# Output projection and routing by token tiles, and a later place for the ring's last two loads

**Profile.** The page is one execution under the profiler, slowest core; times in us unless marked ns, Lnnn a source line. Parts: engine busy times, 40 slices in busy tenths (PEclk is TensorE's granted clock), DMA queues, the critical chain, the costliest instruction groups (busy, mean ns, idle before and its releaser), DMA issues.

```text
span 669.1 us, 9481 instructions
## 1 busy us (share of the span) xinstructions
PE 602.8 (90%) x3448; PEld 409.2 (61%) x3448; DVE 264.5 (40%) x579; ACT 211.2 (32%) x387; POOL 91.6 (14%) x145
## 2 busy tenths in 40 slices
PE   2699999999999999999999975999999988877885
PEld 1685888876767676778888653555545544444442
DVE  3733433266666656667733562111111111111116
ACT  5531432404444444364422550222212221111110
POOL 3100000000000000000000003233333432222200
PEclk9999999999999999989999985999989998889998
DMA  7792640012422155122379495999999999999956
GB/s 253 201 259 73 211 177 0 1 46 36 84 57 95 63 95 188 63 63 63 113 300 410 146 407 195 372 407 407 406 408 408 406 406 409 407 408 406 401 226 262
DMA packets 61661, 156.19 MB, mean 233 GB/s; under 512 B 10804, under 2 KB 23604, under 8 KB 61632
## 3 DMA queue, kind: packets, MB, share of 16 engines
q1 hardware_dynamic: 56096, 145.49, 59.4%
q0 software_dynamic: 4960, 8.23, 3.3%
q10 hardware_dynamic: 576, 2.10, 0.8%
HBM read 147.56 MB, written 16.27 MB: 245 GB/s over the span
## 4 chain that ended last, share of the span: by engine, by line
PE 64%; DMA 19%; DVE 5%; SPq 5%; issue 4%; ACT 3%; POOL 1%; POOLq 0%; DVEq 0%; ACTq 0%
PE ps L1371 39%; DMA w<-in_w 10%; DMA xg<-hn_rows,ixg 7%; PE ps L1657 5%; PE ps L1687 4%; SPq L495 4%; PE ps L1544 3%; PE ps L1472 2%; PE ps L1488 2%; PE ps L1640 2%; DMA xin<-in_x 1%; PE ps L1427 1%; ACT probs L791 1%; PE ps L1718 1%; PE ps L1455 1%
## 5 line engine op out<-in xcount | busy, mean ns | idle before, releaser
L1657 PE MATMUL ps<-w,xT 128*64 128x256 f32 x1024 | 126.7, 398 | 20.7 <-DMA w<-in_w 19.2
L1657 PEld LDWEIGHTS ps<-w,xT 128*64 128x64 f32 x1024 | 77.5, 143 | 76.5 <-issue 38.4
L1303 DVE SCALAR_TENSOR_TENSOR hh<-ps,gcol,ex 128x128 f32<-128x128 f32 x32 | 11.2, 351 | 143.7 <-ACT ex L921 143.7
L1687 PE MATMUL ps<-w2s,hhT 128*64 128x512 f32 x240 | 60.9, 630 | 0.0
L917 ACT ACTIVATE xT<-ps 128x512 f32<-128x512 f32 x32 | 19.1, 597 | 116.5 <-PE ps L1640 116.5
L617 POOL DMA_INDIRECT xg<-hn_rows,ixg x32 | 33.7, 1053 | 25.4 <-POOL ixg L614 25.4
L630 POOL DMA_INDIRECT y_rows<-ye,ixs x30 | 30.9, 1029 | 25.2 <-POOL ixs L627 23.1
L1306 DVE COPY hhT<-ps 128x128 f32<-128x128 f32 x32 | 9.3, 292 | 60.8 <-PE ps L1677 59.6
L1640 PE MATMUL ps<-cst,xg 128*128 128x128 f32 x128 | 23.5, 309 | 9.0 <-DMA xg<-hn_rows,ixg 8.8
L932 ACT ACTIVATE ye<-ps 128x512 f32<-128x512 f32 x30 | 17.9, 597 | 41.9 <-PE ps L1687 41.9
L791 ACT ACTIVATE probs<-sc,nmx 128x144 f32<-128x144 f32 (+3 forms) x32 | 18.1, 568 | 36.0 <-DVE nmx L1086 36.0
(11 more groups left out here) (293 smaller groups left out, 1168.9 us busy)
## 6 DMA issues: line engine op xcount, KB each, us to landing
w<-in_w SPq DMA_DIRECT2D x128, 512.0 KB, 15.6
w2s<-in_w SPq DMA_DIRECT2D x32, 1024.0 KB, 18.2
land_b<-in_w_in SPq DMA_DIRECT2D x4, 2048.0 KB, 18.8
land_s<-in_w_in SPq DMA_DIRECT2D x8, 1024.0 KB, 10.4
y_rows<-zero_rows SPq DMA_DIRECT2D x8, 512.0 KB, 6.7
land_e<-in_w_out SPq DMA_DIRECT2D x2, 2048.0 KB, 8.9
yfin<-y_rows SPq DMA_DIRECT2D x8, 512.0 KB, 7.5
nfb<-nf_rows SPq DMA_DIRECT2D x4, 528.0 KB, 4.4
```

The source lines that it names most:

```text
L1657: last = mm(ps[2 + b][CAP * fh:CAP * (fh + 1), 0:2 * P].rearrange("p (w f) -> p w f", w=2), held, w13[s][:, :, h, k:k + P], start=c == 0 a ...
L1687: last = mm(ps[6 + b][CAP * dh:CAP * (dh + 1), :], hhT[b][:, CAP * j:CAP * (j + 1)], w2s[s][:, j, 512 * dh:512 * (dh + 1)], start=j == 0, ...
```

**Timings so far.**

| | before |
|---|---|
| time, median of 3 runs | 671.71 us (671.49 to 672.34) |
| profiled execution: time, span | 670.95 us, 669.1 us |
| PE busy | 602.8 us (90%) |
| DVE busy | 264.5 us (40%) |
| ACT busy | 211.2 us (32%) |
| POOL busy | 91.6 us (14%) |
| DMA over the span | 156.19 MB, mean 233 GB/s |
| w<-in_w, 128 issues of 512 KB | 15.6 us from issue to landing (median) |
| hn_rows<-hn, 4 issues of 512 KB | 9.3 us from issue to landing (median) |
| xg<-hn_rows (gather), 32 issues | 6.1 us from issue to landing (median) |

**Computes.**

```python
merged = gates[:, :, 0] * y_attn + gates[:, :, 1] * y_pool
h = h + merged @ w_out[l]
hn = rmsnorm(h, norm_ffn_g[l]).reshape(B * L, D_MODEL)      # x * rsqrt(mean(x*x) + eps) * g
# hierarchical_moe(hn):
g_logits = (x2 @ w_group) + b_group
g_top, g_idx = lax.top_k(softmax(g_logits), 1)
e_logits = ((x2 @ w_router) + b_router).reshape(T, 4, 8)
e_sel = take_along_axis(e_logits, g_idx[:, :, None], axis=1)[:, 0]
e_top, e_idx = lax.top_k(softmax(e_sel), 2)
e_w = e_top / sum(e_top) * g_top
# every expert e: y += (silu(x2 @ w1[e]) * (x2 @ w3[e]) * combine[:, e]) @ w2[e]
h = h + y
```

**Change tried.** The projection takes token tiles 0 and 1 together, column half by column half, then tile 2 and tile 3 alone, and all split weights of it stay in SBUF. Between the products of tiles 2 and 3, TensorE transposes, routes and ranks the tiles that are ready. The transposes and logits work on rows before the norm: the gain is multiplied into the router's weights, the norm's factor is applied to the logits, and the rows stored to DRAM carry the factor but no gain; VectorE multiplies the gain in after the gather, in the copy that ScalarE did before. Logits come out with tokens on the partitions, so the fold through `lgT` is gone. Slot 3 of the ring, w1 and w3 of slot 4 and w2 of slot 5 are loaded after the projection; w1 and w3 of slot 5 and w2 of slot 4 when the first three gathers have landed. Two small loads of the gain are added at the start and the gain's broadcast load is gone.

```diff
+                    (gain_r[:, :], norm_ffn_g[0].rearrange("(k p) -> p k", p=P)),
+                    (gain_x[:, :, :], norm_ffn_g[0].rearrange("(h p c) -> p c h", h=2, c=4)),
...
-            sp.wait_ge(acc_done, 6 * NT)
-            for s in range(3, RING - 1):
-                load_expert(s, s)
-
-            sp.wait_ge(lg_done, NT)
-            load_up(RING - 1, RING - 1)
+            sp.wait_ge(acc_done, OUT0 + 2 * NT)
+            load_expert(3, 3)
+            load_up(4, 4)
+            load_down(5, 5)
+
+            for b in range(ROWS):
+                sp.wait_ge(ga[b], 16)
             sp.wait_ge(weights_in, 1)
-            sp.wait_ge(cnt_done, 1)
-            load_down(RING - 1, RING - 1)
+            load_up(5, 5)
+            sp.wait_ge(kept_ok, 1)
+            load_down(4, 4)
...
+            def normed_rows(i, g):
+
+                act.wait_ge(rstd_ok, 2 + g)
+                if i:
+                    act.wait_ge(st_hn2, 16 * i)
+                act.activation(hn2[:, :], h2[:, i, :], ACT.Copy, scale=rstd[:, i:i + 1]).then_inc(rt_ok, 1)
+                act.wait_ge(rt_ok, i + 1)
+                act.dma_start(hn2_rows[2 * P * i:2 * P * (i + 1), :].rearrange("(p h) d -> p (h d)", h=2),
+                              hn2[:, :]).then_inc(st_hn2, 16)
...
-            def x_ev(e, b):
-                act.wait_ge(t_done, e + 1)
-                act.activation(xT[b][:, :], ps[b][:, :], ACT.Copy).then_inc(t_ev, 1)
...
+            for n in range(4):
+                residual(n)
             norm_factors(0)
+            choose(0, 2)
+            residual(4)
+            residual(5)
             norm_factors(1)
+            ranks(0, 2, 0)
+            choose(2, 3)
+            residual(6)
+            ranks(2, 3, 1)
+            residual(7)
+            norm_factors(2)
+            choose(3, 4)
+            ranks(3, 4, 2)
...
+            def x_ev(e, b):
+                dve.wait_ge(t_done, e + 1)
+                tt(xT[b][:, :].rearrange("p (c h t) -> p c h t", c=4, h=2), ps[b][:, :].rearrange("p (c h t) -> p c h t", c=4, h=2),
+                   bc(gain_x[:, :, :].unsqueeze(3), [P, 4, 2, CAP]), ALU.mult).then_inc(t_ev, 1)
...
-            accumulate(N_MOV_B, (mgT, 0), 4, ready=lambda k: pe.wait_ge(mg_lo, k + 1))
-            accumulate(N_MOV_B + 4, (mgT, 0), 0)
...
+            for c in range(2):
+                for kp in range(4):
+                    pe.wait_ge(wout_lo, 4 * c + kp + 1)
+                    steps = [(k2, i) for k2 in range(2) for i in range(2)]
+                    for k2, i in steps if kp < 3 else sorted(steps, key=lambda step: step[1]):
+                        k = 2 * kp + k2
+                        if c == 0 and i == 0:
+                            pe.wait_ge(mg_lo, k + 1)
+                        last = out_step(i, c, k)
+                        if k == KD - 1:
+                            last.then_inc(acc_done, 1)
...
+            out_tile(2, 0, 2)
+            for half in range(2):
+                turn_tile(0, half)
+            out_tile(2, 2, 2)
+            for half in range(2):
+                turn_tile(1, half)
+            out_tile(2, 4, 2)
+            logits(0)
+            out_tile(2, 6, 2)
+            logits(1)
+            out_tile(2, 8, 8)
+            out_tile(3, 0, 3)
+            for half in range(2):
+                turn_tile(2, half)
+            out_tile(3, 3, 3)
+            logits(2)
+            out_tile(3, 6, 2)
+            pe.wait_ge(flat_ok, 1)
+            earlier(0, 2, 0)
+            out_tile(3, 8, 4)
+            turn_tile(3, 0)
+            row_table(0, 2, 0)
+            out_tile(3, 12, 4)
+            earlier(2, 3, 1)
+            turn_tile(3, 1)
+            logits(3)
+            row_table(2, 3, 1)
             keep_clock(3)
+            earlier(3, 4, 2)
```

More of the change, by code:

```diff
@@ L239, in program @@
     gates = sb("gates", [P, 2 * KD, SEQ], 162)
-    mgT = [sb(f"mgT_{n}", [P, KD, SEQ], 124 + 16 * h, F32R) for h, n in enumerate(("hi", "lo"))]
+    mgT = sb("mgT", [P, NT, 2, KD, P], 127.75, F32R)
+    wo_at = ((11, 66), (111.75, 50))
+    wo = [[sb(f"wo{c}{n}", [P, KD, 512], wo_at[c][h], F32R) for h, n in enumerate(("hi", "lo"))] for c in range(2)]
     mg = [sb(f"mg{b}", [P, SEQ], 27 + 4 * b) for b in range(2)]
@@ L245, in program @@
     h2 = sb("h2", [P, NT, D], 27)
[L246 to L250, removed]
+    h2T = [sb(f"h2T{b}", [P, KD, P], 127.75 + 4 * b) for b in range(2)]
+    hn2 = sb("hn2", [P, D], 135.75)
+    rank1 = sb("rank1", [P, 2 * NT, P], 43, F32R)
+    vals = sb("vals", [P, 2 * NT, 4, EXPERTS], 82, F32R)
+    vals_kept = sb("vals_kept", [P, 2 * NT, 4, EXPERTS], 58, F32R)
+    held_at, passing_at, early_at = [62], [139.75], [48]
     def place(at, end, name, shape, dt):
@@ L264, in route, with early @@
     def route(name, shape, dt=F32):
[L265 to L279, removed]
+        return place(passing_at, 143.75, name, shape, dt)
+    def early(name, shape, dt=F32):
+        return place(early_at, 50, name, shape, dt)
+    lg = early("lg", [P, NT, RT])
+    topg = early("topg", [P, NT, 8])
+    tope = early("tope", [P, NT, 8])
+    topi = early("topi", [P, NT, 8], U32)
+    idf = early("idf", [P, NT, 2])
+    gex = early("gex", [P, NT, NG])
+    gtop = early("gtop", [P, NT])
+    ohg = early("ohg", [P, NT, NG])
+    esel = early("esel", [P, NT, NE])
+    p2 = early("p2", [P, NT])
+    r2 = early("r2", [P, NT])
+    oh8 = early("oh8", [P, NT, 2, NE])
+    pick = route("pick", [P, 2 * NT, EXPERTS])
+    pickc = route("pickc", [P, 2 * NT, EXPERTS])
+    wide = route("wide", [P, 2 * NT, EXPERTS])
     chosen = route("chosen", [P, NT, EXPERTS], F32R)
-    rank = held("rank", [P, 2 * NT])
+    cand = route("cand", [P, NT, EXPERTS])
     cmax = held("cmax", [P, 1])
@@ L870, in _ @@
             load_table(ACT.Sqrt)
[L871 to L905, removed]
@@ new lines, in factors @@
+            def factors(g):
+                act.wait_ge(var_ok, 6 + g)
+                cols = (slice(0, 2), slice(2, 3), slice(3, 4))[g]
+                estimate(rstd[:, cols], nw1[:, cols])
+            def normed_rows(i, g):
[6 more added lines that the diff above has]
+                              hn2[:, :]).then_inc(st_hn2, 16)
@@ new lines, in _ @@
+            for n in range(4):
+                half_squares(n, n == 3)
+            for half in range(2):
+                turned_rows(0, half)
+            factors(0)
+            for half in range(2):
+                turned_rows(1, half)
+            normed_rows(0, 0)
+            normed_rows(1, 0)
+            for n in (4, 5):
+                half_squares(n, n == 5)
+            for half in range(2):
+                turned_rows(2, half)
+            factors(1)
+            normed_rows(2, 1)
@@ L907, in _ @@
+            half_squares(6, False)
+            turned_rows(3, 0)
+            half_squares(7, True)
+            turned_rows(3, 1)
+            factors(2)
+            normed_rows(3, 2)
+            for s in range(ROWS):
+                last = act.activation(xg[s][:, :], cst[:, 0:512], ACT.Copy, scale=0.0)
+            last.then_inc(zeroed, 1)
             load_table(ACT.Exp)
             act.wait_ge(exp_in, 1)
-            act.activation(gex[:, :, :], gex[:, :, :], ACT.Exp).then_inc(exp_out, 1)
@@ L1155, in _, with residual @@
                 dve.wait_ge(mg_hi, c + 1)
[L1156 to L1165, removed]
-                    move_lo(N_MOV_B + 4 * c + kp, land_e[c][:, 2 * kp:2 * kp + 2, :])
-                    if kp == 0 and c == 1:
-                        dve.wait_ge(ld_h2, 16 * NT)
-                        residual(0)
-            def norm_rows(i):
-                for cols in (slice(0, 512), slice(512, D)):
-                    stt(hn2[:, i, cols], h2[:, i, cols], rstd[:, i:i + 1], gain_ffn[:, cols],
-                        ALU.mult, ALU.mult).then_inc(hn2_ok, 1)
+                tt(mgT[:, :, 1, c, :], mg[c % 2][:, :].rearrange("p (i t) -> p i t", i=NT),
+                   mgT[:, :, 0, c, :].bitcast(F32), ALU.subtract).then_inc(mg_lo, 1)
+            def residual(n):
+                i, c = OUT_ORDER[n]
+                dve.wait_ge(acc_done, OUT0 + n + 1)
+                half = h2[:, i, 512 * c:512 * (c + 1)]
+                tt(half, half, ps[OUT_BANK[i][c]][:, :], ALU.add).then_inc(h2_ok, 1)
             def norm_factors(g):
-                cols = slice(2 * g, 2 * g + 2)
+                cols = (slice(0, 2), slice(2, 3), slice(3, 4))[g]
                 dve.wait_ge(sq_sum, 5 + g)
@@ L1182, in norm_factors, with top8, choose @@
                 refine(rstd[:, cols], nw1[:, cols], nw3[:, cols])
-            residual(1, (0, 1, 2))
+                dve.sem_inc(rstd_ok, 1)
+            def top8(top, src, tiles):
+                for i in tiles:
+                    last = dve.max(top[:, i, :], src[:, i, 0:NE])
+                link(last)
+                for i in tiles:
+                    last = dve.max_index(topi[:, i, :], top[:, i, :], src[:, i, 0:NE])
+                link(last)
```

(178 more changed lines are left out.)

164 lines of the change are left out of this document (76 added, 88 removed).

**Outcome.** Run time went up by 0.96%.

| | before | after |
|---|---|---|
| median | 672.03 us (4 runs) | 678.64 us (4 runs) |
| ratio, 95% interval | | 1.0096 (1.0064 to 1.0128) |
| span of the profiled execution | 669.1 us | 676.7 us |

What follows compares the result with a forecast made beforehand. The prediction took the expert weight stream, and how early it runs without a break, to bound the kernel. An earlier first free slot (-3.7 us) and an already running stream (about -1.5 us) gave 666.5 us, range 662.0 to 671.0.

Steps and rivals of the forecast that it cites:

- What bounds the kernel: Whole kernel: the expert weight stream, 407 GB/s from 440 us on, sets the end; what counts is its early unbroken run.
- The projection's end: Output projection: with transposes, three logits and small products inside, it ends about 8.5 us later, near 384.7 us.
- From the projection's end to the gather: Behind the projection: only the last tile's work remains, 14 to 16 us to the gather's issue, then 6.2 us to landing.
- From the landing to the first free slot: Expert 0's start: it frees its first slot after the same 7.5 us, about 413.5 us, which is 3.7 us earlier.
- Late last loads: Behind the first gathers: the last two loads, 3.1 MB or 7.7 us, fill expert 0's 7.5 us; about -1.5 us.
- The size of the gain without the stalls: Whole kernel: -3.7 us from the earlier free slot and about -1.5 us from the running stream, giving 666.5 us.
- The gather's landing as the other side: Projection to gather: queued store and PE waits land the gather 5 us later, about 676 us; slower kernel given 0.08.

**Why the prediction was wrong.**

The main cause of the measured outcome is two stalls of TensorE inside the reordered output projection. With them the projection lasted 16.4 us longer, more than the 11.1 us that routing by tiles saved behind it, so the first gathers landed 4.5 us later (414.10 against 409.62 us) and everything behind them ended later. With a second piece of weights split earlier and the last four product steps put ahead of the transposes that waited, both stalls were gone and the kernel took 670.63 us instead of 678.64 us, against 672 us before (ratio 0.9982, interval 0.9958 to 1.0007). That edit also moved 1.5 us of other TensorE work behind the projection, so the 8.0 us are not the stalls alone. Without the stalls the change is worth nothing measurable; with them it costs 1%.

Point by point:

- **What bounds the kernel.** I said that the weight stream sets the end and that what counts is how early it runs without a break, which follows from when the first gathers have landed. That held to within some 3 us. Over eight kernels the landing moved between 406.6 and 418.7 us, and the span always ended 259.5 to 262.9 us after it. The most tempting rival is the start of the ring's loads behind the projection, 15.6 us later than before, with the hole in the stream grown from one slice of 10 us to more than two. Holding them back still further, by 8.6 us, left the kernel at 679.26 us (interval up to 682.2 us), so this start has slack, though a cost of 1 or 2 us isn't excluded. One reading was wrong: at the hole of 410 us before, all six slots of the ring had been loaded or were landing, the last load having been issued at 403.31 us, and not five and a half.
- **The projection's end, the step that failed.** I had it end 8.5 us later, near 384.7 us; it ended at 393.1 us. The sum held only the work that was put inside. That work was estimated at 8.6 us and took 9.5 us in the chain, but by luck in part: seven half-tile transposes took 3.4 (3.6 estimated), three logits 5.1 (3), small products 0.9 (2). Missing were the waits that the new order makes: TensorE stood still from 335.7 to 338.1 us and from 384.9 to 387.6 us, 5.1 us together when counted from where the next product could have begun (the profile, which counts from the modelled end of the last one, has 2.3 and 2.6 us). Twelve products behind the second wait then took 3.98 instead of 2.72 us, while the granted clock of 380 to 390 us was 0.90 and of 390 to 400 us 0.84. In two of the experiments that keep the first wait (the middle loads held back, and TensorE's order changed alone) the clock fell behind that one too, to 0.85 and 0.87 from 340 to 350 us, and 90 products took 1.6 us more than here. A further 1.4 us is a reading error: I took 376.17 us, where the chain leaves the projection, for its end, which was 377.5 us.
- **Why the first wait arises.** A piece of output weights has two of the eight slices of the depth. For all four token tiles it was 24 products, 5.4 us at 0.227 us each; for two tiles it is 12, 2.7 us. Splitting the next piece could begin only after the last gated product of the up-projection, and took ScalarE 1.05 and VectorE 1.24 us on top of 2.6 us of gating (333.17 to 335.75 us). The 5.4 us had hidden this, if barely (before, the second piece was split at 338.91 us and TensorE came to it at 339.27 us); the 2.7 us did not.
- **Why the second wait arises.** VectorE works in program order. The residual that TensorE's transposes needed stood behind 1.4 us of ranks and 3.3 us of the choice for tile 2, and TensorE had only the 2.9 us of four projection steps to do meanwhile. Twelve more products that needed nothing were in the program right behind the transposes.
- **From the projection's end to the gather.** Estimated at 14 to 16 us to the issue and 6.2 us to the landing; measured 15.2 and 5.83 us. Right; from the projection's end to the landing it was 21.0 us, 11.1 us better than the 32.1 us before.
- **From the landing to the first free slot.** I left the 7.5 us of before unchanged; the first reload of a slot was issued 8.8 us after the landing (422.90 and 414.10 us). Expert 0's first 32 products took 6.65 us instead of 5.44, while the granted clock of 410 to 420 us was 0.59 instead of 0.74. This is 1.3 us of the 3.1 us that were lost between landing and end.
- **Late last loads.** The last two loads of the ring (3.1 MB) wait for the first three gathers. I expected them to fill the time in which expert 0 frees its slot and to bring 1.5 us. This place alone, in the kernel before, changed nothing that could be measured (671.81 us): the gather with no load beside it took 3.04 instead of 6.16 us, and as much was lost behind it. In the changed kernel they brought no such faster gather, 5.83 us, as the middle loads now ran into it (416 GB/s from 410 to 412 us); with the late wait removed it took 678.08 us.
- **The size of the gain without the stalls.** The 670.63 us are still 4.1 us above my 666.5. Counted from the projection's start the gather then landed 2.8 us earlier than before (72.95 and 75.79 us), not 3.7 us earlier, and the 1.5 us for the late loads did not show; the rest, about 1.7 us, is within the noise of the median.
- **The gather's landing as the other side.** I had named waits inside the interleaved projection, together with a store of rows that queues behind the new loads, as the way to a slower kernel, with the gather 5 us later and 676 us. It was 4.5 us later and 678.64 us. The store was no part of it: the last one took 8.16 us, less than the 9.3 us that was the median of the four before. The waits were written down, but given too small a chance (0.08 for a slower kernel): the term for waits inside the projection was left at nothing in the likeliest case.

The arithmetic of the profiled executions closes: the projection began 0.9 us earlier (the up-projection took 1.7 us less, at a granted clock of 1.00 instead of 0.94 from 290 to 310 us, which is chance) and took 16.4 us more, from its end to the landing it was 11.1 us less (21.0 against 32.1), and from landing to end 3.1 us more. That is 7.5 us, and the spans differ by 7.6 us (676.7 and 669.1).

**What to carry to other kernels.**

When work is moved into the shadow of a long TensorE stage, add up not only the work but, for each hand-over, what the feeding engine has to do first in its program order and how much free work TensorE holds at that point; halving the products per piece of weights halves the cover of the split that feeds it. Put the product steps that need nothing ahead of the first work that waits for another engine. Where a saving and a cost are both above 10 us and nearly equal, as 11.1 and 16.4 us here, the forecast must be wide enough for a few unhidden waits of 2 to 3 us.

**What the runs showed of the hardware.**

**Logits with tokens held cost more, though less was streamed.** The form before held the 36 router columns and streamed 128 tokens; the new form holds 128 tokens and streams 40 columns. For one tile's logits the chains have 1.00 us before and 1.71 us after, both at a granted clock of 1.00:

```profile
384.63 1.00 PE ps L1581 x16
```

```profile
363.34 1.71 PE ps L1651 x16
```

Weight loads, before and then after (engine, line, shapes, count | busy us, mean ns | idle):

```profile
L1581 PEld LDWEIGHTS ps<-hn2T,w_rt 128*36 128x36 f32 x64 | 3.3, 113 | 0.5 <-issue 0.5
```

```profile
L1651 PEld LDWEIGHTS ps<-w_rt,h2T 128*128 128x128 f32 x64 | 7.7, 191 | 1.2 <-ACT h2T L895 0.9
```

A load of 128 columns took 191 ns, one of 36 columns 113 ns. The Trainium skill, "TensorE: Matmul & The Clock Gate", section "LDWEIGHTS (loading the stationary operand)", says that a weight load's time goes by the number of columns held. The direction agrees with this trace; the ratio here was 1.7 for 3.6 times the columns. The two forms differ in one thing more, as the one before sent even and odd slices to two halves of the PSUM partitions; no run separates the two.

**A gather's time depends on what else moves.** The first gather took 3.04 us in the kernel before with its last two weight loads moved behind it (the DMA engines moved 62 to 64 GB/s from 404 to 408 us), and 5.18 to 6.56 us in the seven other executions, where weight loads ran into it or beside it (404 and 412 GB/s in the kernel before in the same 4 us). The Trainium skill, "DMA: Bandwidth & Descriptors", section "Queues, rings and completion order", says that each DMA engine takes turns between its queues packet by packet, which agrees with what the run with the middle loads held back shows: their last one was issued by 407.5 us, the gather at 411.24 us, and after this had landed at 417.80 us the engines still moved 398 GB/s from 418 to 420 us, 0.8 MB, more than the two gathers of 256 KB that stood behind it; nothing else was issued until 420.1 us. So the gather did not wait for all the loads issued before it.
